# The gates' bias and the masks loaded as one row each and spread by TensorE

**Trace summary.** The page is one execution under the profiler, slowest core; times in us unless marked ns, Lnnn a source line. Parts: engine busy times, 40 slices in busy tenths (PEclk is TensorE's granted clock), DMA queues, the critical chain, the costliest instruction groups (busy, mean ns, idle before and its releaser), DMA issues.

```text
span 1127.6 us, 11058 instructions; the slowest of 8 cores (1121.6 to 1127.6 us)
## 1 busy us (share of the span) xinstructions
PE 979.2 (87%) x4312; PEld 571.0 (51%) x4312; DVE 809.7 (72%) x848; ACT 597.9 (53%) x542; POOL 3.8 (0%) x15
## 2 busy tenths in 40 slices
PE   4649689999999677999999989999898889888987
PEld 1106367777777344565555545554354335444553
DVE  2456388898898858987888877796667566656673
ACT  2132345656556658866666666674445433544452
POOL 0000000000000000000000000000000000000000
PEclk9758699999999898989999999999998889888989
DMA  9999999999999979999999999999999999999994
GB/s 287 334 337 336 334 336 284 338 333 339 336 333 330 333 259 331 331 331 334 339 340 337 337 339 336 339 338 331 337 347 333 336 343 338 336 339 342 330 336 174
DMA packets 53280, 369.38 MB, mean 328 GB/s; under 512 B 5836, under 2 KB 7788, under 8 KB 9196
## 3 DMA queue, kind: packets, MB, share of 16 engines
q1 hardware_dynamic: 52940, 368.41, 97.1%
q10 hardware_dynamic: 288, 0.26, 0.1%
HBM read 368.12 MB, written 0.52 MB: 327 GB/s over the span
## 4 chain that ended last, share of the span: by engine, by line
DMA 26%; PE 21%; DVE 8%; ACT 5%; issue 2%; DVEq 0%; ACTq 0%
DMA raw<-w_ua 15%; PE ps L568 7%; PE ps L570 6%; PE ps L569 6%; DVE w_lo L1138 6%; ACT w_hi L840 4%; DMA raw<-w_gb 4%; DMA raw<-w_wo 2%; DMA raw<-w_ga 2%; DMA raw<-w_pa 2%; DMA raw<-w_dn 2%; PE ps L717 1%; PE ps L733 0%; ACT L960 0%; PE ps L736 0%
## 5 line engine op out<-in xcount | busy, mean ns | idle before, releaser
L1138 DVE TENSOR_TENSOR w_lo<-raw,w_hi 128x2048 fp32r<-128x2048 f32 (+1 forms) x209 | 467.9, 2248 | 133.8 <-ACT w_hi L840 133.2
L840 ACT ACTIVATE w_hi<-raw 128x2048 fp32r<-128x2048 f32 (+1 forms) x209 | 391.7, 1881 | 254.9 <-DMA raw<-w_ua 92.7
L569 PE MATMUL ps<-w_hi,h_hi 128*67 128x512 f32 (+2 forms) x704 | 286.6, 407 | 0.0
L570 PE MATMUL ps<-w_lo,h_hi 128*67 128x512 f32 (+2 forms) x704 | 286.5, 407 | 0.0
L568 PE MATMUL ps<-w_hi,h_hi 128*67 128x512 f32 (+1 forms) x480 | 199.1, 415 | 52.9 <-DVE w_lo L1138 52.5
L1152 DVE SCALAR_TENSOR_TENSOR acc<-raw,cact,acc 128x1024 f32<-128x1024 f32 x92 | 118.0, 1283 | 63.8 <-DMA raw<-ada_w 62.1
L570 PEld LDWEIGHTS ps<-w_lo,h_hi 128*67 128x67 f32 (+2 forms) x704 | 100.8, 143 | 70.4 <-issue 9.2
L569 PEld LDWEIGHTS ps<-w_hi,h_hi 128*67 128x67 f32 (+2 forms) x704 | 101.4, 144 | 61.7 <-issue 7.3
L568 PEld LDWEIGHTS ps<-w_hi,h_hi 128*67 128x67 f32 (+1 forms) x480 | 68.8, 143 | 115.6 <-DVE w_lo L1138 72.9
L568 PE MATMUL ps<-w_hi,h_lo 128*66 128x512 f32 (+1 forms) x224 | 92.6, 413 | 24.0 <-DVE w_lo L1138 24.0
L574 PE MATMUL ps<-h_hi,w_lo 128*128 128x512 f32 x256 | 104.4, 408 | 7.9 <-DVE h_lo L1131 4.8
(11 more groups left out here) (166 smaller groups left out, 775.9 us busy)
## 6 DMA issues: line engine op xcount, KB each, us to landing
raw<-ada_w SPq DMA_DIRECT2D x96, 1024.0 KB, 19.6
raw<-w_ua SPq DMA_DIRECT2D x44, 1024.0 KB, 19.7
raw<-w_ul SPq DMA_DIRECT2D x44, 1024.0 KB, 21.2
raw<-w_dn SPq DMA_DIRECT2D x43, 1024.0 KB, 18.8
raw<-w_x SPq DMA_DIRECT2D x16, 1024.0 KB, 18.2
raw<-w_gr SPq DMA_DIRECT2D x16, 1024.0 KB, 13.5
raw<-w_gb SPq DMA_DIRECT2D x16, 1024.0 KB, 19.8
raw<-w_ga SPq DMA_DIRECT2D x16, 1024.0 KB, 20.1
```

Of the source, the lines that this page charges most:

```text
L569: pe.matmul(out, a_hi, b_hi, start=False, stop=False)
L570: return pe.matmul(out, a_hi, b_lo, start=False, stop=stop)
L840: act.activation(hi, full, ACT.Copy).then_inc(hi_made, 1)
L1138: v.tensor_tensor(lo, full, hi.bitcast(F32), ALU.subtract).then_inc(lo_made, 1)
```

**Old kernel.**

| | before |
|---|---|
| time, median of 3 runs | 1117.11 us (1117.1 to 1119.26) |
| the profiled execution, span of its slowest core | 1127.6 us |
| TensorE busy | 979.2 us (87%) |
| VectorE busy | 809.7 us (72%) |
| ScalarE busy | 597.9 us (53%) |
| main DMA queue, share of 16 engines | 97.1% |
| read from HBM | 368.12 MB, 327 GB/s over the span |

**Reference program.**

```python
mod = c_act @ ada_w[l] + ada_b[l]
sh1, sc1, gt1, sh2, sc2, gt2 = [m[:, None, :] for m in jnp.split(mod, N_ADA, axis=-1)]
h = rms_norm(x, norm_mix_g[l]) * (1.0 + sc1) + sh1
z = h @ w_in[l] + b_in[l]
x_rnn, g_rnn, x_pool, g_br = jnp.split(z, [D_RNN, 2 * D_RNN, 2 * D_RNN + D_POOL], axis=-1)
xr = causal_dwconv(x_rnn, conv_w[l], conv_b[l])
ya = rg_lru(xr, ...) * jax.nn.gelu(g_rnn)
yb = multiscale_pool(x_pool, pool_w[l], pool_b[l], pool_scale[l])
gate_a, gate_b = jnp.split(jax.nn.sigmoid(g_br), N_BRANCH, axis=-1)
merged = gate_a * (ya @ proj_a[l]) + gate_b * (yb @ proj_b[l])
x = x + gt1 * (merged @ w_out[l])
h = rms_norm(x, norm_ffn_g[l]) * (1.0 + sc2) + sh2
up = causal_dwconv(h @ w_up[l], ffn_conv_w[l], ffn_conv_b[l])
u_act, u_lin = jnp.split(up, 2, axis=-1)
x = x + gt2 * ((jax.nn.silu(u_act) * u_lin) @ w_down[l])
return rms_norm(x, final_g)
```

**Patch.** The bias comes as one row of 4096 values in one load. At the start of each gate chunk TensorE multiplies a column of ones with its 512 values into the accumulator, so the bias is in PSUM before the weights are; the sigmoid reads PSUM, and `gate_in` and the additions are gone. The sigmoid now stands at one place in ScalarE's order, by the third unit of the next chunk (the second unit for `pb`). `const` comes as one row, is spread over 128 partitions by a matmul with ones and copied out of PSUM by ScalarE; the column that differed by position is made from the mask with a second small matmul (`in_range`). Its load is issued before the first weights.

```diff
 EDGES = CORES - 1
-MASK_AT, ROW_AT, EDGE_AT, FIRST_AT = 0, POOLED, POOLED + 1, POOLED + 1 + EDGES * (TAPS - 1)
+MASK_AT, EDGE_AT, FIRST_AT = 0, POOLED, POOLED + EDGES * (TAPS - 1)
 COUNT_AT = FIRST_AT + EDGES
...
     params_ffn = dram("params_ffn", [P, NPAR_FFN])
-    consts = dram("consts", [P, NCONST])
-    gate_bias = dram("gate_bias", [EXT, NT, 2 * P])
+    consts = dram("consts", [1, NCONST])
+    gate_bias = dram("gate_bias", [1, NT, 2 * P])
     w_of = {
...
         bias_at = 2 * LANE
-        gate_b_in = lo_f[0:EXT, :, bias_at:bias_at + 2 * P]
+        gate_b_in = lo_f[0:1, :, bias_at:bias_at + 2 * P]
         squares1 = lo_f
...
         yb_lo, t = at("yb_lo", [P, PT, EXT], F32R, t)
-        gate_in, t = at("gate_in", [P, 2, MC], F32, t)
         gate_a, t = at("gate_a", [P, MC], F32, t)
...
         const, o = at("const", [P, NCONST], F32, o)
+        const_row, o = at("const_row", [1, NCONST], F32, o)
+        in_range, o = at("in_range", [P, 1], F32, o)
         mod, o = at("mod", [P, 6 * NT], F32, o)
...
         ps = ctx.enter_context(nc.psum_tensor("ps", [P, 8, MC], F32))
-        GATE_BANK, SUM_BANK, DOWN_BANK = 4, 4, 4
+        GATE_BANK, SUM_BANK, DOWN_BANK, CONST_BANK = 4, 4, 4, 7
...
             if name in ("ga", "gb"):
-                return gate_biased, 2 * n + (name == "ga") + 1
+                return gate_made, 2 * n + (name == "ga") + 1
             if name == "pb":
...
         params_in, consts_in, x_in = sem("params_in"), sem("consts_in"), [sem(f"x_in{q}") for q in range(NQ)]
-        x_own_in, bias_in, out_done = sem("x_own_in"), [sem(f"bias_in{n}") for n in range(NQ)], sem("out_done")
+        x_own_in, bias_in, out_done = sem("x_own_in"), sem("bias_in"), sem("out_done")
+        const_spread, const_kept = sem("const_spread"), sem("const_kept")
         const_ready, sig_c, cact_ready = sem("const_ready"), sem("sig_c"), sem("cact_ready")
...
         yb_made, yb_hi_made, yb_lo_made = sem("yb_made"), sem("yb_hi_made"), sem("yb_lo_made")
-        gate_biased, gate_made, from_b_made = sem("gate_biased"), sem("gate_made"), sem("from_b_made")
+        gate_made, from_b_made = sem("gate_made"), sem("from_b_made")
         merged_made, mg_hi_made, mg_lo_made = sem("merged_made"), sem("mg_hi_made"), sem("mg_lo_made")
...
             sp.dma_start(par[:], params).then_inc(params_in, 16)
+            sp.dma_start(const_row[:], consts).then_inc(consts_in, 16)
             for q in range(NQ):
...
                 sp.dma_start(xT[:, qs], x_t[q]).then_inc(x_in[q], 16)
-            sp.dma_start(const[:], consts).then_inc(consts_in, 16)
             for key in units[NQ:]:
...
                     sp.wait_ge(unit_done, w_at[("x", HEADS - 1, 1)] + 1)
-                if key in (("gr", 3, 0), ("gr", 3, 2), ("gb", 0, 1), ("gb", 0, 3)):
-                    n = (("gr", 3, 0), ("gr", 3, 2), ("gb", 0, 1), ("gb", 0, 3)).index(key)
-                    sp.dma_start(gate_b_in[:, 4 * n:4 * n + 4], gate_bias[:, 4 * n:4 * n + 4]).then_inc(bias_in[n], 16)
+                if key == ("gr", 3, 0):
+                    sp.dma_start(gate_b_in, gate_bias).then_inc(bias_in, 16)
                 if key == ("gb", 0, 0):
...
                 m = hi.shape[2]
+                biased = name in ("ga", "gb")
+                if biased and k == 0:
+                    pe.wait_ge(bias_in, 16)
+                    first = 4 * n + (2 if name == "gb" else 0)
+                    pe.matmul(ps[0:m, acc_bank(chunk)].rearrange("p (a c) -> p a c", a=2), ones[0:1, 0:m],
+                              gate_b_in[:, first:first + 2], start=True, stop=False)
                 last = len([x for x in units_of(chunk) if x[0] == name]) - 1
...
                     mm = three(ps[0:m, acc_bank(chunk)], hi[:, QT * k + t], lo[:, QT * k + t],
-                               *parts(key, t, MC, 0, MC), start=k == 0 and t == 0, stop=k == last and t == QT - 1)
+                               *parts(key, t, MC, 0, MC), start=k == 0 and t == 0 and not biased, stop=k == last and t == QT - 1)
                 mm.then_inc(unit_done, 1)
...
             pe.wait_ge(const_ready, 4)
+            pe.wait_ge(consts_in, 16)
+            pe.matmul(ps[:, CONST_BANK, 0:NCONST], ones[0:1, :], const_row[:], start=True, stop=True)
+            pe.matmul(ps[0:EXT, CONST_BANK, NCONST:NCONST + 1], const_row[:, MASK_AT + POOLED - EXT:MASK_AT + POOLED],
+                      ones[0:1, 0:1], start=True, stop=True).then_inc(const_spread, 1)
             for t in range(NT):
...
             def sigmoid(chunk):
-                n = 2 * chunk[1] + (chunk[0] == "ga")
-                act.wait_ge(gate_biased, n + 1)
+                act.wait_ge(unit_done, chunk_end(chunk))
                 if chunk[1]:
...
                 gate = gate_a if chunk[0] == "ga" else gate_b
-                act.activation(gate[0:EXT], gate_in[0:EXT, n % 2], ACT.Sigmoid).then_inc(gate_made, 1)
+                act.activation(gate[0:EXT], ps[0:EXT, acc_bank(chunk)], ACT.Sigmoid).then_inc(gate_made, 1)
...
             act.activation(rstd1, rstd1, ACT.Sqrt).then_inc(std1, 1)
+            act.wait_ge(const_spread, 1)
+            act.activation(const[:], ps[:, CONST_BANK, 0:NCONST], ACT.Copy)
+            act.activation(in_range[0:EXT], ps[0:EXT, CONST_BANK, NCONST:NCONST + 1], ACT.Copy).then_inc(const_kept, 1)
             keep_sums(0)
...
                             rows_out(before)
-                    if k == 3 and before[0] == "gb":
+                    if k == min(2, len(keys) - 1) and before[0] in ("gb", "ga"):
                         sigmoid(before)
-                    if k == 1 and CH[c - 2][0] == "ga":
-                        sigmoid(CH[c - 2])
                     if k == (2 if chunk == ("wo", 0) else 3) and chunk != ("ua", 0) and before[0] not in ("gr", "xp"):
...
+                v.wait_ge(const_kept, 1)
                 v.wait_ge(z_made, 2 * (h + 1))
...
                 name, n = chunk
-                if name in ("gr", "xp", "wo", "ua", "ul", "dn"):
+                if name not in ("pb", "pa"):
                     return
...
                 v.wait_ge(unit_done, chunk_end(chunk))
-                if name in ("gb", "ga"):
-
-                    i = 2 * n + (name == "ga")
-                    if i >= 2:
-                        v.wait_ge(gate_made, i - 1)
-                    v.wait_ge(bias_in[n], 16)
-                    first = 4 * n + (2 if name == "gb" else 0)
-                    bias = gate_b_in[:, first:first + 2]
-                    v.tensor_tensor(gate_in[0:EXT, i % 2].rearrange("p (a c) -> p a c", a=2),
-                                    ps[0:EXT, b].rearrange("p (a c) -> p a c", a=2), bias, ALU.add).then_inc(gate_biased, 1)
                 if name == "pb":
...
                 ts = slice(QT * j, QT * (j + 1))
-                if j == 0:
-                    v.wait_ge(consts_in, 16)
                 v.wait_ge(xp_made, j + 1)
...
                 step(v.reciprocal(token[0:EXT], token[0:EXT]))
-                v.tensor_tensor(token[0:EXT], token[0:EXT], const[0:EXT, ROW_AT:ROW_AT + 1], ALU.mult).then_inc(token_ready, 1)
+                v.tensor_tensor(token[0:EXT], token[0:EXT], in_range[0:EXT], ALU.mult).then_inc(token_ready, 1)
...
         "params_ffn": np.ascontiguousarray(np.concatenate([by_tile(params[n]) for n, _ in PARTS_FFN], 1)),
-        "gate_bias": np.ascontiguousarray(np.broadcast_to(
-            b_in0[gates_at:].reshape(2, NQ, 2, 2 * P).transpose(1, 0, 2, 3).reshape(1, NT, 2 * P), (EXT, NT, 2 * P))),
+        "gate_bias": np.ascontiguousarray(
+            b_in0[gates_at:].reshape(2, NQ, 2, 2 * P).transpose(1, 0, 2, 3).reshape(1, NT, 2 * P)),
         "ada_w": np.ascontiguousarray(blocks(ada, slice(None), AC, AT)[BLOCKS]),
...
         pos = np.arange(start, end)
-        const = np.zeros((P, NCONST), np.float32)
+        const = np.zeros((1, NCONST), np.float32)
         const[:, MASK_AT:MASK_AT + POOLED] = pos[P0:] >= 0
...
         const[:, FIRST_AT:COUNT_AT] = pos[edges] != 0
-        const[0:EXT, ROW_AT] = pos[E0:] >= 0
         for g, w in enumerate(WINDOWS):
```

**Estimate beforehand.** The prediction took the kernel to be bound by its DMA stream: 1117.1 us less 3.2 us for bias loads and 0.3 us for constants, with the added TensorE work absorbed, gave 1113.6 us, range 1111.0 to 1117.0 us.

**After the run.** Run time stayed within half a per cent, up by 0.19%.

| | before | after |
|---|---|---|
| time, median of 15 runs each | 1118.34 us (1117.1 to 1119.61) | 1120.86 us (1118.15 to 1175.79) |
| ratio | | 1.0019, 95% interval 1.0011 to 1.0027 |
| HBM read | 368.12 MB | 366.87 MB |
| the profiled execution, slowest core | 1127.6 us | 1119.2 us |

A forecast was written before the change was run, and what follows sets the result against it.

The forecast's parts named there:

- the 3.2 us of bias loads: Four removed bias loads of 264 KB, 1.08 MB, issued from 450 us on, priced at 335 GB/s as 3.2 us saved.
- Every byte less in this part of the stream should bring the end forward.: Gates' stage from 480 us: DMA share 0.99 to 1.00, so removed bytes shorten the kernel; bias loads counted as 3.2 us.
- Issued behind the gap, where nothing later takes the time back.: Bias loads issued from 450 us on, after the stream's one long gap, so their 3.2 us was counted in full.
- The gap at 395 us: The one long gap in the DMA stream, 395 to 425 us, share 0.79; it might swallow part of the constants' saving.
- The queue of loads runs some 20 us deep, so a lag of one or two microseconds does not stop the stream.: Gates' stage: weight loads stand some 20 us in the queue, so a TensorE lag of one or two us is harmless.
- Eight bias matmuls, 5.6 us of TensorE, absorbed.: Gates' stage: eight added one-row fp32 matmuls at 0.7 us, 5.6 us of TensorE, hidden by idle time and queue depth.
- The eight additions that VectorE loses: Gates' stage: VectorE loses eight additions of 0.68 us; nothing was entered for them in the sum.
- The constants, 0.3 us.: Kernel start: 188.5 KB less, 0.6 us of stream, counted as 0.3 us after a small early load and the gap.
- The strongest way to the other side: TensorE limits from 480 us to the gates' end, 5.6 us delays slot release, stream stalls: 1119.5 us; no separate chance.
- The chance of slower by over 0.2%: Whole kernel: slower by over 0.2% got 0.08, within 0.2% got 0.22, faster by over 0.2% got 0.70.

**Why the prediction was wrong.**

The main cause of the measured outcome: the bytes that the change saves lie right ahead of a stretch in which TensorE, not the stream of weights, sets the pace, and there the saving turned into a standstill of the stream. Around 480 to 500 us TensorE spends its time on one weight unit (the pooling product, 48 short matmuls) and on the start of the first gate chunk, at a granted clock that falls to 0.50, the 1.2 GHz level; the slots of the weights are not given back, and the queue runs dry. In the kernel after, the stream moved 305 GB/s from 475 to 520 us against 335 GB/s before, a standstill of 4.4 us against 0.4 us. That eats the 3.2 us of bias loads. With the four old loads put back, unused, the standstill was gone (335 GB/s) and the kernel after went from 1.0039 to 0.9978 of the time before, while the same input tensor without its loads left it at 1.0041. In the profiled executions of the kernel after without and with these loads, the lead of 5.3 us that the first had at the end of the first two gate chunks (491.9 against 497.2 us) was 0.9 us one gate chunk later and gone at the last gate unit.

What turned a lost saving into a loss goes along with the new TensorE work in front of the end of that standstill. The first of the eight bias matmuls takes 1.90 us there, and four more of them at that place cost 7.2 us, 1.8 us each. Without the first one, cores with a mean granted clock of 0.93 or more were 1.9 us faster than in the kernel before on their chip; with it, on another chip, such cores were 2.8 us slower than before. The two were not run on one chip, so this part is argued and not shown.

Point by point:

- "Every byte less in this part of the stream should bring the end forward." This is the step that failed: 3.2 us of saved stream time were counted in full at the end of the kernel, and brought nothing. It was read from a DMA share of 0.99 to 1.00 between 480 and 520 us. The same row had TensorE at 39.77 of 40 us. Both were full, and the bias loads themselves were part of what kept the stream full: without them the share fell to 0.89 to 0.95 on all eight cores. A full queue says that the stream was not yet stopped, not by how much it could be ahead. The Trainium skill, "Perfetto Trace Analysis", section "Optimization Strategy", says that kernels sometimes have several regimes, with the most-contended engine changing over time; the trace agrees, with TensorE first in the chain of the kernel after (32% of the span, DMA 16%) where the DMA was first before (26% and 21%).
- "Issued behind the gap, where nothing later takes the time back." The gap at 395 us was the one that was seen. The next place to stop showed in the trace of before only as a wait: on core 0 the load queue waited 6.5 us for the slot behind the pooling product, at a median of 13.5 us from issue to landing. After, it waited 7.3 us, at a median of 10.5 us.
- "The queue of loads runs some 20 us deep, so a lag of one or two microseconds does not stop the stream." The 20 us were of loads issued at 528 and 558 us. Those issued from 455 to 500 us landed in 10 to 18 us before and in 6 to 12 us after. The depth was taken from the wrong stretch (both figures are of core 0).
- "Eight bias matmuls, 5.6 us of TensorE, absorbed." The size was too small. The 0.60 us that it went by is one record of an fp32 matmul, and a matmul stands as two; the pair takes 1.00 us at the full clock, and the first took 1.90 us, so the eight are 8.9 us. Their sum was also the wrong measure. On cores with a mean granted clock of 0.93 or more the seven later ones cost nothing that shows: without the first alone such cores took 1107.8 us, without all eight 1107.5 us, and four extra ones at 585 us cost 0.7 us, where four extra ones at the first place cost 7.2 us. At a mean clock of 0.89 to 0.91 the seven later ones cost 4.8 us (1122.4 against 1117.6 us).
- The eight additions that VectorE loses and the new place of the sigmoid stood in the sum at nothing. Neither shows as a loss: both stand in the kernel with the old loads put back, which took 0.9978 of the time before.
- "The constants, 0.3 us." Nothing contradicts it: with this part of the change alone the ratio was 0.9975, interval 0.9944 to 1.0005, and the cores with a mean clock of 0.93 or more were 1.1 us faster, within twice the error. The start was not where the loss came from.
- The strongest way to the other side was given as TensorE being the limit of the gates' stage and stopping the stream, with 1119.5 us. That is near what happened, but the stream stopped in one place of 10 us and not along the whole stage. TensorE had next to no idle time up to 650 us, yet four bias matmuls more at 585 us cost only 0.7 us. The chance of slower by over 0.2% had been put at 0.08; the measured 0.19% lies just short of that.

The sum as it turned out, in the profiled executions: 3.2 us of bias loads and 0.6 us of constants saved, 4.0 us more of standstill, which leaves 0.2 us lost; measured were 2.5 us by the medians. So the standstill accounts for the lost saving and not for the loss beyond it. Three things stay open. Putting the loads back gained 4.8 us on cores with a mean clock of 0.93 or more, though the standstill that it removes is (335 - 311) x 45 / 338 = 3.2 us and the bytes themselves take 3.2 us, so that the account comes out even and the measurement does not; in the profiled executions the difference came up behind the gates' stage. Taking 792 KB of bias loads out of the kernel before, without any added TensorE work, made such cores 3.1 us faster, by a timed ratio (0.9981, interval 0.9954 to 1.0009) too wide to confirm it; two cores at a full clock had no standstill there (342 and 328 GB/s). That speaks for missing bytes and added TensorE work being needed together, but the parts were not run on one chip. And leaving out only the first bias matmul gave 1.0064 (interval 1.0034 to 1.0094), on a chip where many cores had a lowered clock; how much of that is the chip is not known.

**What to carry to other kernels.**

Before pricing saved bytes at the stream's rate, look at the next place where the load queue waits for a buffer, and at how long the loads issued there take to land: what they stand in the queue is all the lead that the stream has, and bytes saved ahead of such a place may give nothing back, as here. New work on the engine that gives the buffers back is priced by its place: ahead of the release that the stream waits for it cost its full time here, at the clock of that stretch; behind it, with a queue of 13 us and a full clock, next to nothing. Where two engines are both full in a row, take the time of both out of it before promising the time of one.

**What was not expected of the hardware.**

- The granted clock fell from 1.00 to 0.50 while TensorE had no idle time in the rows: the mean of 5 us was 0.50 from 485 to 490 us in the kernel after, and went in the kernel before from 0.75 to 0.56 between 485 and 495 us, with TensorE 5.00 of 5.00 us busy and its weight loads 5.00 of 5.00 in the first of them. What ran there were matmuls of 66 columns, each with its own weight load, so that a busy TensorE in these rows was no sign of a full clock.
- An fp32 matmul that sums over one partition only (1x66 by 1x512) took as long as one that sums over 128: two records of 587 to 640 ns for most, against 599 ns a record in the down product of the kernel before; 1.00 us for the pair in the chain at a granted clock of 1.00, 1.90 us at the lowered one.
- The cores of one program did not have the same clock on one of the chips: 0.897 to 0.899 on four and 0.941 to 0.944 on two others in one execution, with spans of 1119 to 1125 us and 1104 to 1108 us.
